# The last pass of a convolution loop written out, with the operand pieces of the next stage prepared inside it

### What is the reference?

```python
def short_conv_layer(x, prev, g, w_in, w_conv, w_out):
    T = x.shape[1]
    u = rms_norm(x, g) @ w_in
    b_gate, c_gate, h, z = jnp.split(u, 4, axis=-1)
    c = c_gate * h
    cp = jnp.concatenate([prev.astype(c.dtype), c], axis=1)
    conv = w_conv[0] * cp[:, 0:T]
    for j in range(1, CONV_W):
        conv = conv + w_conv[j] * cp[:, j:j + T]
    y = jax.nn.silu(z) * (b_gate * conv)
    return x + y @ w_out, cp[:, T:]
```

### What does the change do?

The loops of VectorE and ScalarE over the convolution steps run seven times instead of eight, and the eighth step is written out behind them. In that step ScalarE writes the high part of piece q right after the weight granule that the same count of `w_used` lets it write. VectorE writes the remainders of pieces 0 to 3 ahead of its wait for the last unit (`done(3)`) and those of pieces 4 to 7 behind the last product into `yT`. Piece 7 still waits for that product (`y_out`). The programs of TensorE, GpSimd and the DMA queue are as before.

```diff
 VectorE
-            with dve.Fori(0, B) as i:
-                link.enter(i, 6)
+            def conv_step(i, last):
...
                 v.tensor_copy(kcs, ps[:, 6, 0:HD]).then_inc(kc_out, 1)
+                if last:
+                    for q in range(HALF):
+                        rest(q, MIXED, mixed)
                 done(3)
...
                 v.tensor_tensor(yT[:, bass.ds(i * 2, 2), :], bc, ez, ALU.mult).then_inc(y_out, 1)
+                if last:
+                    for q in range(HALF, PIECES):
+                        rest(q, MIXED, mixed)
                 dve.wait_ge(kct_full, i + 1)
...
-            link.leave(B)
-            for q in range(PIECES):
-                rest(q, MIXED, mixed)
+            with dve.Fori(0, B - 1) as i:
+                link.enter(i, 6)
+                conv_step(i, False)
+            link.leave(B - 1)
+            conv_step(B - 1, True)
 ScalarE
+            def lead_piece(q, src):
+                for d, x in src(q):
+                    ins = s.copy(hn_hi[d], x)
+                ins.then_inc(hn_hid, 1)
...
-            with act.Fori(0, B) as i:
+            def conv_step(i, last):
...
-                lead_w(i, 0, 28, 32 + HS)
+                if last:
+                    for q in range(PIECES):
+                        lead_w(i, 0, 28 + q, 29 + q)
+                        act.wait_ge(w_used, HS + U_MIX * HALF - PIECES + q + 1)
+                        act.wait_ge(y_out, q + 2)
+                        lead_piece(q, mixed)
+                else:
+                    lead_w(i, 0, 28, 32 + HS)
...
-            act.wait_ge(w_used, HS + U_MIX * HALF)
-            lead(MIXED, mixed, lambda q: (y_out, q + 2))
+            with act.Fori(0, B - 1) as i:
+                conv_step(i, False)
+            conv_step(B - 1, True)
```

More of the change, by code:

```diff
@@ L1515, in lead @@
                         act.wait_ge(*ready(q))
-                    for d, x in src(q):
-                        ins = s.copy(hn_hi[d], x)
-                    ins.then_inc(hn_hid, 1)
+                    lead_piece(q, src)
                     beside(q)
```

### What does the profiler show before the change?

The page is one execution under the profiler, slowest core; times in us unless marked ns, Lnnn a source line. Parts: engine busy times, 40 slices in busy tenths (PEclk is TensorE's granted clock), DMA queues, the critical chain, the costliest instruction groups (busy, mean ns, idle before and its releaser), DMA issues.

```text
span 1882.1 us, 41989 instructions
## 1 busy us (share of the span) xinstructions
PE 1754.2 (93%) x14517; PEld 1633.3 (87%) x14517; DVE 864.7 (46%) x1132; ACT 690.1 (37%) x1299; POOL 1150.7 (61%) x990
## 2 busy tenths in 40 slices
PE   5999999999999989999899798999999998998798
PEld 2999999999999989999799687978787887977698
DVE  4414312421432137245488756566564756566500
ACT  3333333333334334444444232333333332333333
POOL 1566666666666757677468556667565656664565
PEclk9999999999999989999899899999999999999899
DMA  8578878888863437556465576766666675764453
GB/s 244 182 254 258 260 256 256 265 262 261 267 224 123 145 120 253 188 190 207 152 179 155 180 221 186 245 204 203 209 204 211 205 227 178 251 202 148 154 165 107
DMA packets 274469, 385.91 MB, mean 205 GB/s; under 512 B 18711, under 2 KB 210604, under 8 KB 273836
## 3 DMA queue, kind: packets, MB, share of 16 engines
q1 hardware_dynamic: 269226, 375.53, 63.2%
q10 hardware_dynamic: 5156, 9.39, 1.4%
HBM read 375.46 MB, written 25.90 MB: 213 GB/s over the span
## 4 chain that ended last, share of the span: by engine, by line
PE 40%; issue 27%; POOL 27%; DVE 4%; POOLq 1%; ACT 0%; DMA 0%; DVEq 0%; SPq 0%; ACTq 0%
PE ps L664 35%; POOL w_lo L599 26%; PE ps L668 5%; DVE big L1378 1%; POOLq L598 1%; DVE big L1383 0%; DVE big L1248 0%; DVE big L1350 0%; DVE big L1355 0%; DVE big L1379 0%; DVE big L1314 0%; DVE big L1338 0%; POOLq L610 0%; DMA big<-in_w_qz 0%; DVE big L1336 0%
## 5 line engine op out<-in xcount | busy, mean ns | idle before, releaser
L599 POOL TENSOR_TENSOR w_lo<-wring,w_hi 128x512 fp32r<-128x512 f32 x672 | 909.2, 1358 | 449.2 <-ACT w_hi L1509 374.1
L664 PE MATMUL ps<-hn_hi,w_hi 128*128 128x320 f32 x2960 | 951.1, 321 | 58.6 <-DVE hn_lo L1141 29.9
L664 PE MATMUL ps<-hn_hi,w_lo 128*128 128x320 f32 x2960 | 923.3, 312 | 0.0
L664 PE MATMUL ps<-hn_lo,w_hi 128*128 128x320 f32 x2960 | 923.2, 312 | 0.0
L664 PEld LDWEIGHTS ps<-hn_hi,w_hi 128*128 128x128 f32 x2960 | 563.5, 190 | 91.0 <-issue 56.2
L664 PEld LDWEIGHTS ps<-hn_lo,w_hi 128*128 128x128 f32 x2960 | 564.0, 191 | 1.5
L664 PEld LDWEIGHTS ps<-hn_hi,w_lo 128*128 128x128 f32 x2960 | 562.6, 190 | 0.5
L1509 ACT CAST w_hi<-wring 128x512 fp32r<-128x512 f32 x480 | 295.6, 620 | 548.6 <-PE ps L664 543.2
L605 POOL TENSOR_SCALAR w_hi<-wring 128x512 fp32r<-128x512 f32 x128 | 87.2, 682 | 171.6 <-PE ps L664 118.1
L664 PE MATMUL ps<-big 128*32 128x512 f32 (+7 forms) x1216 | 141.0, 385 | 28.4 <-issue 18.3
L317 ACT COPY big<-ps 128x512 f32<-128x512 f32 x160 | 86.9, 588 | 162.7 <-PE ps L668 161.2
(11 more groups left out here) (155 smaller groups left out, 1272.1 us busy)
## 6 DMA issues: line engine op xcount, KB each, us to landing
wring<-in_w_in_a SPq DMA_DIRECT2D x128, 512.0 KB, 5.9
big<-in_cache_kv SPq DMA_DIRECT2D x128, 512.0 KB, 5.5
wring<-in_cache_kv SPq DMA_DIRECT2D x192, 256.0 KB, 3.7
wring<-in_w_qz SPq DMA_DIRECT2D x128, 256.0 KB, 3.9
wring<-in_w_kv SPq DMA_DIRECT2D x48, 512.0 KB, 3.6
wring<-in_w_out_a SPq DMA_DIRECT2D x32, 512.0 KB, 3.4
wring<-in_w_qz SPq DMA_DIRECT2D x32, 512.0 KB, 4.0
wring<-in_state_win SPq DMA_DIRECT2D x64, 256.0 KB, 3.8
```

Source lines behind the costliest of these rows:

```text
L599: nc.gpsimd.tensor_tensor(w_lo[:, h], raw, as_f32(w_hi[:, h]), ALU.subtract).then_inc(split_out, 1)
L664: return nc.tensor.matmul(out, lhsT, rhs, start=start, stop=stop, **kw)
```

### How fast was the old version?

| | before |
|---|---|
| median of 3 runs | 1887.68 us (1884.46 to 1890.73) |
| profiled execution, its own time | 1883.9 us |
| span of its records | 1882.1 us |
| TensorE busy | 1754.2 us, 93% of the span |
| GpSimd busy | 1150.7 us, 61% |
| VectorE busy | 864.7 us, 46% |
| ScalarE busy | 690.1 us, 37% |
| mean granted TensorE clock | 0.974 of full speed |

### Faster or slower?

The edit saved 0.54% of the run time.

The changed kernel takes 1876.52 us (median of 9 runs, 1871.31 to 1883.22), the kernel before 1886.63 us (9 runs, 1882.89 to 1892.06): a ratio of 0.9946, 95% interval 0.9927 to 0.9964, or about 10.1 us less (6.8 to 13.8). The forecast was 1881.3 us with a range from 1877.0 to 1886.0. Of the 29 further runs of the kernel before that the experiments use, one (1897.96 us) fell in a slow state and stands in no ratio and no mean.

A forecast was written before the change was run, and what follows sets the result against it. The prediction took TensorE to bound the kernel where the change acts. Idle time of 3.66 us plus 2.8 us of half clock gave 6.4 us less, 1887.7 - 6.4 = 1881.3 us, in a range from 1877.0 to 1886.0 us.

The forecast's parts named there:

- TensorE waits 3.66 us for the first remainder: Between the convolution loop's last transpose and the projection: TensorE idles until VectorE writes the first remainder; removing this saves 3.66 us.
- the half clock behind the wait: Behind the idle time, 22 matmuls take 5.99 us at half clock instead of 3.2 us; full clock saves another 2.8 us.
- ScalarE, VectorE and GpSimd keep up: In and just behind the last unit: ScalarE has 1.26 us of work per 1.76 us granule, and no TensorE wait remains.
- The way to a slower kernel: In the last unit: eight held-up GpSimd subtractions, TensorE waiting about 1 us for each, give 1889.3 us; slower had chance 0.04.
- the stages behind the projection just move forward: After the boundary: later stages follow by dependence and only start earlier, leaving the total gain at 6.4 us.

### Why was the prediction right at the boundary and wrong in the total?

The change took 6.6 us out of the point where the convolution loop ends, as forecast, and the rest of the measured 10.1 us is scatter between executions that the range left no room for. It goes mostly with the clock of TensorE in other places.

**That TensorE waits 3.66 us for the first remainder and that the change takes the wait away: right.** The first product of the projection came 3.93 us after the loop's last transpose before and 0.03 us after it with the change. With VectorE's remainders put back behind the step, and ScalarE's casts left inside it, the wait came back (3.64 us) and the kernel took 1884.34 us, ratio 0.9993 (0.9971 to 1.0015) to the kernel before. The forecast booked 3.66 us for this, the idle time; the removed wait was worth 3.91 us.

**That the half clock behind the wait comes from the idle time and costs 2.8 us: right.** The change removed the wait, and the 10.3 us behind the boundary ran at a granted clock of 1.00. With the wait kept, but filled with matmuls of constants, the clock stayed full and the projection's first unit ended 2.7 us sooner after the loop's last transpose. The two small misses, 3.66 for 3.91 us and 2.8 for 2.68 us, cancelled in part, which is luck. The size of the fall isn't fixed: with the wait back in another execution, the products ran at half clock for 3.2 us instead of 6.0, and the fall cost 1.4 us.

**That ScalarE, VectorE and GpSimd keep up: right.** ScalarE still waited for TensorE between its casts, remainders 0 to 3 were written 3.8 us before the last unit ended, and 4 to 7 took 4.1 us. The way to a slower kernel that the prediction feared, GpSimd held up for all eight granules of the last unit, did not come about: only three of its subtractions ran beside VectorE's remainders. They took 1.71 to 1.89 us instead of 1.30 us, and TensorE waited for none of them. For most of the time in which pieces 0 to 3 were written GpSimd was idle anyway. From the last transpose to the first addition behind the projection's first unit it was 21.10 us before and 14.51 us after, 14.51 us again in a second execution.

**That the stages behind the projection just move forward, 6.4 us in all: here the sum failed.** It put any other difference at nothing. The stages do move forward, but not at the same clock. In the changed kernel's profiled execution a wait of 2.04 us in a later stage was followed by full clock, in that of the kernel before by half clock for some microseconds, though the wait was the same. Over the runs the time follows the mean granted clock by 1.8 us for 0.001. The nine runs of the change had a mean clock of 0.9749; 12 more of the same kernel had 0.9731 and were 3.8 us slower, at 1880.44 us, ratio 0.9980 (0.9959 to 1.0001). The clock difference of 0.0018 is worth 3.2 of the 3.8 us. Over all 21 runs of the change and 28 of the kernel before the gain is 6.5 us (4.1 to 8.9), which is what the boundary gives; a lasting further gain of 3.5 us isn't seen. That the scatter is the clock is shown by this agreement over the runs and not by a run that held the clock fixed. A comparison at equal clock put the two series 3.5 and 4.1 us below the kernel before, near the wait alone, but missed by 2.6 us for the kernel with the filled wait.

The Trainium skill's page "TensorE: Matmul & The Clock Gate", section "What's actually happening", says that the watch on TensorE's activity runs free of the kernel's start, so that the moment of a change of clock varies from run to run. This case agrees: behind the wait of 3.6 us the clock was full again 6.0 us after the first product in one execution and 3.2 us after it in another (VectorE's remainders put back). It goes further than that section, since behind the same 2.04 us of waiting the fall came in one execution and not in the other.

**The range was the mis-sized number.** It left 4.3 us below the forecast. The changed kernel's single runs spread over 12 us (1871.31 to 1883.22), and the median of nine lay 4.8 us below the forecast, 0.5 us outside. Of the 4.8 us, 1.05 us is the base, since the median of three runs of the kernel before, 1887.68 us, became 1886.63 us with nine; 0.2 us is the boundary; the other 3.5 us is the scatter. What the three runs of before showed of their spread (6.3 us) was too little to size it by.

### What carries over to other kernels?

Where one stage hands its operand to the next in place, count the wait of the matmul engine twice: its length, and the products at half clock behind it, which here added 1.4 to 2.7 us to 3.9 us. Free the old operand piece by piece, and move every engine that takes part: ScalarE's part alone left the wait as it was (3.64 us). When a gain is below half a per cent, don't trust one series: here nine runs gave 10.1 us and twelve more 5.6 us. Pool the series, and look for one event that isolates the edited stretch; here that gave 14.51 us twice, while the total moved by 4 us. A comparison at equal granted clock helps, but try it on a kernel whose answer is known: here it missed one by 2.6 us.

### What did the runs show of the hardware?

The same wait, with the same work around it, is followed by half clock in one execution and by full clock in another (2.04 us idle; 32 against 43 products in the next 6 us). Behind a wait of 3.6 us the products ran at half clock for 6.0 us in one execution (the kernel before) and for 3.2 us in another (ScalarE's part alone). Matmuls whose result nobody reads, put into a 3.9 us wait, kept the granted clock at 1.00 in that execution, the upper of its two levels (2.4 GHz), and the products behind them followed each other by 0.147 us instead of 0.267 us. GpSimd's subtraction of two SBUF tiles took 1.71 to 1.89 us instead of 1.30 us where it ran beside VectorE's (the changed kernel).
